# The expert activations of a decoder trunk, worked in steps of four rows instead of eight

### What is the reference?

```python
def peer(h, norm_g, w_q, sub_keys, u, v):
...
    experts = (e1 * N_KEYS + e2).reshape(T, PEER_HEADS * PEER_TOPK)
    gates = jax.nn.softmax(cs, axis=-1).reshape(T, PEER_HEADS * PEER_TOPK)

    def chunk(args):
        xc, ec, gc = args
        uc = jnp.take(u, ec, axis=0)
        z = jnp.einsum('td,ted->te', xc, uc).astype(jnp.float32)
        act = jax.nn.gelu(z) * gc
        vc = jnp.take(v, ec, axis=0)
        return jnp.einsum('te,ted->td', act.astype(vc.dtype), vc)
```

### Which lines change?

A round's eight rows stay eight rows in the rings. VectorE, ScalarE and TensorE handle them as two steps of four: after four rows of `z` VectorE runs the four small operations on four columns, waits for a tanh on four columns and makes four weights; only then does it take the next four u rows. ScalarE makes four diagonals after each step's weights. TensorE's program is unchanged: it waits for each diagonal. GpSimd's program is unchanged too.

```diff
--- before.py
+++ after.py
@@ -40,6 +40,8 @@
 N_EXPERTS = N_KEYS * N_KEYS
 PHASES = 4
 RING = 8
+STEP = 4
+STEPS = RING // STEP
 GROUPS = TOPK // RING
 ROUNDS = HEADS * GROUPS
 SLOTS = HEADS * TOPK
@@ -746,30 +748,35 @@
 
                     at = lambda per, value: value if i is None else i * (GROUPS * per) + value
                     g = (lo + n) % GROUPS
-                    c = slice(g * RING, (g + 1) * RING)
-                    for r in range(RING):
+                    for step in range(STEPS):
+                        step_of(i, n, at, g, step)
+
+                def step_of(i, n, at, g, step):
+
+                    c = slice(g * RING + step * STEP, g * RING + (step + 1) * STEP)
+                    for r in range(step * STEP, (step + 1) * STEP):
 
                         dve.wait_ge(u_in[r], at(16, 16 * (first + n + 1)))
                         V.scalar_tensor_tensor(out=u_ring[:, r, :], in0=u_ring[:, r, :], scalar=1.0, in1=xp[:, t, :],
                                                op0=ALU.mult, op1=ALU.mult,
                                                accum_out=z[:, g * RING + r:g * RING + r + 1]).then_inc(u_used, 1)
-                    dve.wait_ge(u_used, at(RING, RING + (first + n + 1) * RING))
-
-                    gate = (first + n) * RING
-                    gate = gate_all[:, gate:gate + RING] if i is None else gate_all[:, bass.ds(i * (GROUPS * RING) + gate, RING)]
+                    dve.wait_ge(u_used, at(RING, RING + (first + n) * RING + (step + 1) * STEP))
+
+                    gate = (first + n) * RING + step * STEP
+                    gate = gate_all[:, gate:gate + STEP] if i is None else gate_all[:, bass.ds(i * (GROUPS * RING) + gate, STEP)]
                     rows.tick(tt(gz[:, c], gate, z[:, c], ALU.mult))
                     rows.link(tt(zi[:, c], z[:, c], z[:, c], ALU.mult))
                     rows.link(V.tensor_scalar(zi[:, c], zi[:, c], GELU_CUBE, 1.0, ALU.mult, ALU.add))
                     rows.link(tt(zi[:, c], zi[:, c], z[:, c], ALU.mult))
                     dve.sem_inc(zi_ready, 1)
 
-                    dve.wait_ge(ez_ready, at(1, first + n + 1))
+                    dve.wait_ge(ez_ready, at(STEPS, (first + n) * STEPS + step + 1))
                     V.scalar_tensor_tensor(out=act_w[:, c], in0=ez[:, c], scalar=1.0, in1=gz[:, c], op0=ALU.add,
                                            op1=ALU.mult).then_inc(act_ready, 1)
 
                 if hi - lo > GROUPS:
                     with dve.Fori(0, (hi - lo) // GROUPS) as i:
-                        rows.enter(i, ROW_LINKS * GROUPS)
+                        rows.enter(i, ROW_LINKS * STEPS * GROUPS)
                         for n in range(GROUPS):
                             round_of(i, n)
                     rows.leave((hi - lo) // GROUPS)
@@ -787,7 +794,7 @@
                     r0 = RING - LAST_ROWS
                     last = v_ring[:, r0, :]
                     weight = lambda r: act_w[:, TOPK - RING + r:TOPK - RING + r + 1]
-                    dve.wait_ge(act_ready, PHASES * ROUNDS)
+                    dve.wait_ge(act_ready, PHASES * ROUNDS * STEPS)
                     dve.wait_ge(v_in[r0], 16 * PHASES * ROUNDS)
                     link(V.tensor_scalar(last, last, weight(r0), None, ALU.mult))
                     for r in range(r0 + 1, RING):
@@ -984,11 +991,16 @@
                 def round_of(i, n):
                     at = lambda per, value: value if i is None else i * (GROUPS * per) + value
                     g = (lo + n) % GROUPS
-                    c = slice(g * RING, (g + 1) * RING)
-                    act.wait_ge(zi_ready, at(1, first + n + 1))
+                    for step in range(STEPS):
+                        step_of(n, at, g, step)
+
+                def step_of(n, at, g, step):
+                    c = slice(g * RING + step * STEP, g * RING + (step + 1) * STEP)
+                    done = (first + n) * STEPS + step + 1
+                    act.wait_ge(zi_ready, at(STEPS, done))
                     A.activation(ez[:, c], zi[:, c], ACT.Tanh, scale=GELU_SCALE).then_inc(ez_ready, 1)
-                    act.wait_ge(act_ready, at(1, first + n + 1))
-                    for r in range(rows_for_pe(phase, lo + n)):
+                    act.wait_ge(act_ready, at(STEPS, done))
+                    for r in range(step * STEP, min((step + 1) * STEP, rows_for_pe(phase, lo + n))):
 
                         act.wait_ge(v_used, at(RING, (first + n) * RING + r + 2))
                         A.activation(diag[:, r, :], ident[:, :], ACT.Copy,
```

### What does the profiler show before the change?

One profiled execution on the slowest core, in us unless ns is written; L12 is line 12 of the kernel. 1 busy time (PEld: TensorE's weight loads), 2 busy tenths in 40 slices (PEclk: granted clock), 3 DMA queues, 4 the chain that ended last, 5 costly groups with the idle time before them and its releaser, 6 DMA issues.

```text
span 1837.2 us, 18557 instructions
## 1 busy us (share of the span) xinstructions
PE 1457.5 (79%) x5144; PEld 850.9 (46%) x5144; DVE 1111.3 (60%) x2843; ACT 276.6 (15%) x757; POOL 1154.4 (63%) x1094
## 2 busy tenths in 40 slices
PE   7977687997988786988778787987988867776676
PEld 7866344664547344544346443553446423232232
DVE  2637775665565575785535487585545497744444
ACT  1211011211111111121111011111201111111111
POOL 0003776776755676677764677677776677767665
PEclk9988888998989898999888888998999988887888
DMA  8845999999999999999998999999999789999998
GB/s 330 308 176 181 345 379 362 401 412 402 328 393 362 346 358 385 378 412 371 372 385 330 337 325 371 401 412 404 327 395 405 277 298 352 365 340 374 356 357 321
DMA packets 164522, 649.15 MB, mean 353 GB/s; under 512 B 18656, under 2 KB 18912, under 8 KB 151648
## 3 DMA queue, kind: packets, MB, share of 16 engines
q0 software_dynamic: 147456, 536.94, 77.7%
q1 hardware_dynamic: 16992, 111.27, 15.3%
HBM read 647.09 MB, written 1.05 MB: 353 GB/s over the span
## 4 chain that ended last, share of the span: by engine, by line
PE 49%; issue 17%; DVE 13%; another core or an unknown queue 6%; POOL 6%; DMA 5%; ACT 3%; POOLq 0%; SPq 0%; DVEq 0%; ACTq 0%; PEldq 0%
PE acc L1247 30%; PE bank L1063 8%; DVE u_ring L753 7%; PE bank L1067 7%; POOL v_ring L370 3%; DMA u_ring<-in_u,idx_cur 3%; POOL u_ring L370 3%; DMA v_ring<-in_v,idx_cur 2%; ACT diag L994 1%; PE bank L1172 1%; PE bank L1202 1%; DVE arena L385 1%; ACT arena L845 1%; PE scp L1081 1%
## 5 line engine op out<-in xcount | busy, mean ns | idle before, releaser
L1247 PE MATMUL acc<-v_ring,diag 128*128 128x512 f32 x2040 | 973.7, 639 | 237.2 <-ACT diag L994 166.1
L370 POOL DMA_INDIRECT v_ring<-in_v,idx_cur x512 | 596.2, 1164 | 331.9 <-PE acc L1247 150.5
L1247 PEld LDWEIGHTS acc<-v_ring,diag 128*128 128x128 f32 x2040 | 414.2, 206 | 775.4 <-issue 612.4
L753 DVE SCALAR_TENSOR_TENSOR u_ring<-u_ring,xp 128x1024 f32<-128x1024 f32 x512 | 609.2, 1224 | 204.2 <-DMA u_ring<-in_u,idx_cur 170.2
L370 POOL DMA_INDIRECT u_ring<-in_u,idx_cur x512 | 537.9, 1051 | 196.6 <-issue 160.7
L1067 PE MATMUL bank<-w_ring,xT 128*128 128x256 f32 x768 | 177.4, 390 | 14.4 <-issue 9.3
L1067 PEld LDWEIGHTS bank<-w_ring,xT 128*128 128x128 f32 x768 | 149.2, 196 | 40.6 <-issue 14.1
L767 DVE SCALAR_TENSOR_TENSOR act_w<-ez,gz 128x8 f32<-128x8 f32 x64 | 10.7, 167 | 258.8 <-ACT ez L989 198.0
L1063 PE MATMUL bank<-xT,w_ring 128*128 128x128 f32 x1280 | 152.4, 280 | 13.5 <-issue 9.3
L1063 PEld LDWEIGHTS bank<-xT,w_ring 128*128 128x128 f32 x1280 | 149.7, 196 | 20.1 <-issue 15.4
L994 ACT ACTIVATE diag<-ident,act_w 128x128 f32<-128x128 f32 x510 | 156.2, 388 | 17.3 <-DVE act_w L767 9.1
(11 more groups left out here) (128 smaller groups left out, 805.9 us busy)
## 6 DMA issues: line engine op xcount, KB each, us to landing
w_ring<-in_wall SPq DMA_DIRECT2D x92, 1024.0 KB
u_ring<-in_u,idx_cur POOLq DMA_INDIRECT x512
v_ring<-in_v,idx_cur POOLq DMA_INDIRECT x512
u_ring<-in_wall SPq DMA_DIRECT2D x4, 1024.0 KB, 9.9
v_ring<-in_wall SPq DMA_DIRECT2D x4, 1024.0 KB, 9.9
gains<-in_gains SPq DMA_DIRECT2D x5, 512.0 KB, 13.5
h<-in_x SPq DMA_DIRECT2D x2, 512.0 KB, 8.9
arena<-in_amask SPq DMA_DIRECT2D x1, 576.0 KB, 11.6
```

Source lines behind the costliest of these rows:

```text
L370: nc.gpsimd.indirect_dma_start(out=ring[:, r, :], out_offset=None, in_=table, in_offset=bass.IndirectOffsetOnAxis(ap=idx_cur[:, g * RING + ...
L753: V.scalar_tensor_tensor(out=u_ring[:, r, :], in0=u_ring[:, r, :], scalar=1.0, in1=xp[:, t, :], op0=ALU.mult, op1=ALU.mult, accum_out=z[:, ...
L1247: ins = M(acc[:, s], diag[:, r, :], v_ring[:, r, s], start=False, stop=hi == ROUNDS and n == hi - lo - 1 and r == count_of - 1)
```

### How fast was the old version?

| | before |
|---|---|
| time, median of 3 runs (us) | 1848.6 (1831.59 to 1853.47) |
| time of the profiled execution (us) | 1839.38 |
| its span (us) | 1837.2 |
| TensorE matmul busy (us, share) | 1457.5 (79%) |
| VectorE busy | 1111.3 (60%) |
| ScalarE busy | 276.6 (15%) |
| GpSimd busy | 1154.4 (63%) |
| mean granted TensorE clock | 0.899 |
| DMA moved | 649.15 MB, mean 353 GB/s |

### Did it help?

The edit cost 1.3% of the run time.

Side by side with the kernel before, in ten runs each, the changed kernel takes 1846.96 us (1836.43 to 1864.2) and the kernel before 1844.2 us (1814.24 to 1853.47). The ratio is 1.013, with a 95% interval of 1.0071 to 1.0188: slower, by less than 2 per cent. The comparison leaves out runs more than 1.5 per cent above a kernel's fastest, and the kernel before had one fast run (1814.24 us), so that 1.013 rests on its four fastest of ten, while the medians differ by only 2.8 us. The means of all ten runs are 1850.2 and 1839.4 us, 10.8 us apart, with an uncertainty of about 5 us. By the two ratios the change cost 1.3 or 0.4 per cent, and the interval around 0.4 holds zero. It brought no gain.

The account below looks back on a forecast made before the run. The prediction took indirect row transfers (DMA) to bound the kernel. About -13 us from idle DMA and +5 us for small VectorE operations made -8 us, so 1840 us, with a range of 1812 to 1868 us.

Parts of the forecast that it names:

- size class: Whole kernel: time within 2% of before, chance 0.78; faster by over 2% had 0.12, slower by over 2% 0.10.
- the direction: Whole kernel: the terms summed to -8 us, slightly faster, called no measurable change.
- the early start: TensorE at each round's start: first diagonals come four rows, 5.2 us, sooner, where it stood idle 8.66 and 4.78 us.
- the strongest way to the other side: VectorE's tanh wait, now ahead of four u rows: 1 us exposed in some 43 waits, 1892 us; slower-over-2% chance 0.10.
- -13 us of gain: Idle DMA in the three leakiest stretches: a quarter to a half of 34 us won back, about -13 us.
- +5 us of small operations: VectorE's added operations: 64 x 0.8 = 53 us, mostly hidden, a tenth charged, +5 us.
- The cover of the second half: VectorE's second four rows (5.2 us) and five small operations (0.8 us) fit behind 8 us of first-half matmuls.
- The slots: GpSimd's v_ring transfers: slots come free sooner, where it waited 150.5 us; worth little because the queues are already full.

### Why was the prediction wrong?

I predicted 1840 us, a hair faster; the kernel took 1846.96 us, inside the range of 1812 to 1868 us, and came out slower by a ratio of 1.013 (1.0071 to 1.0188) in one comparison and 1.004 (0.9993 to 1.0087) in another. The size class (within 2 per cent) held, the direction didn't.

**The main cause.** After four u rows VectorE now waits for a tanh in the middle of the round, and ScalarE often reaches that tanh late, because its in-order program has a piece of the next phase's work first. 23 such waits make 260.9 us in the profile after, and in all 23 the tanh starts within 0.2 us of the end of such an operation; meanwhile four u rows stay unread and GpSimd waits 161.4 us for their slots. With that wait moved behind all eight rows and everything else of the change kept, the kernel took 1837.03 us against 1850.9 us for the change on the same chip. That move takes away the early start too, so the 13.9 us are the net of the two: the wait ate up all that the early start earned. (The kernel before took 1848.36 us on that chip, so against it the net is 2.5 us, within the noise.)

**The step that failed** was to give the wait no term in the sum. It stood in the prediction as the strongest way to the other side, with 1 us exposed in 43 waits, and the sum had only -13 us of gain and +5 us of small operations. Put alone into the kernel before, the wait cost 126 us (1974.71 against 1848.36 us), some three times that rival's 43 us; a part of it may be TensorE's clock, granted at 0.873 there and at 0.899 before. It doesn't show in the change's time because the first four rows' matmuls fill the time after each late tanh. That this is worth about 124 us is an estimate, 126 less the 2.5 us by which the change is slower; it was not measured by itself. The result is a small difference of two large numbers, and I had sized only small ones.

**The cover of the second half held.** I said that four more u rows (5.2 us) and the small operations fit behind the first four rows' matmuls. In a round with a tanh 21.28 us late, TensorE ran all 32 matmuls in one stretch of 14.00 us, without a break for the second step. (The 15.5 us that I used as the lower length of such a stretch came from a view that ended after 30 of 32 matmuls; the whole one is 16.37 us long, which changes nothing.)

**The early start was there, and turned into another wait.** TensorE's wait for diagonals fell from 166.1 to 56.4 us, and its wait for v rows, 1.5 us before, became 144.4 us. Idle time before the gather's matmuls went from 237.2 to 230.2 us. I had said that queues already full make such waits worth little, and counted 13 us. In the last phase, where nothing stands between the rounds, that was right: 100.1 us of the waits for v rows lie there, and from its first u row to the end it took 370.9 us before and 368.3 us after. In the phases before it the early start is worth more. In two kernels whose VectorE makes the weights without waiting for the tanh, steps of four took 1855.34 us and steps of eight 1905.85 us, 41 to 50 us apart by means and by medians. So the gain was sized too low as well.

**The slots.** I said v slots would come free sooner: GpSimd's wait for them went from 150.5 to 15.1 us. I didn't see that its program would stand four transfers earlier instead, before u slots, for 161.4 us. An in-order issuer that is held anyway only changes the place where it stands.

**The small operations.** I charged +5 us for five operations per round. Ten of them alone cost 15 us (1863.31 against 1848.36 us), so by estimate about 7 us for five: the term had the right size.

What stays open: what in turn makes the work ahead of the tanh late (in the round shown ScalarE stood 25.90 us before its copy of the next phase's input, for a releaser that the profile doesn't name); how much of the 126 us is the wait and how much the clock; why the kernel freed of the tanh wait, in steps of eight, is 2.4 per cent slower than before; how much the unread u rows cost as against VectorE's own later work being put off, which no run separates; and why the small operations don't show where the eight rows are read first.

### What carries over to other kernels?

Cutting a step finer doubles its waits for other engines, and not only its instructions. Before you cut, look at what the other engine's program has ahead of the answer (here 198.0 us of waits for tanh on 64 instructions already told it), and ask which buffers stay occupied while one waits: put the wait behind the work that frees buffers, not ahead of it. Where a new wait and a new overlap fall into the same moment, price each by itself before taking their difference.

### What did the runs show that I had not expected?

- One tanh of four columns per round, with nothing else changed, cost 7.2 per cent (1974.71 against 1848.36 us). It takes 0.20 us by itself; it cost that much because of where it stood in two in-order programs. The Trainium skill, "PSUM — Partial Sum Buffer", section "Engine vs sequencer instructions", says that ScalarE's and VectorE's queues are strict first-in first-out; the timelines here agree, where the u rows behind one such wait stayed unread for 26.24 us.
- Taking VectorE's wait for tanh away made the kernel with steps of eight slower, not faster: 1905.85 us, ratio 1.0239 (1.0146 to 1.0332).
- The total idle time before TensorE's gather matmuls was nearly constant, 237.2, 230.2 and 252.1 us for the kernel before, the change and the one with eight rows first, while its releaser changed from diagonals to v rows and back.
